# Bias and maximum in one VectorE pass, and each head's values product behind the next head's scores

### Which function is being tuned?

```python
DIFF_HEADS = 8; DIFF_DH = 64; Q_BLOCK = 128
# per block of 128 queries, both maps m of every head h
s = einsum('bqhmd,bkhmd->bhmqk', qi, k_new) * DIFF_DH ** -0.5
s = s + bias[rel_bucket]                    # T5 bias, by head
s = where(kpos <= pi, s, -inf)
a = softmax(s)
w = a[:, :, 0] - lam * a[:, :, 1]
o = einsum('bhqk,bkhe->bqhe', w, v_new)
```

### What does the change do?

The queries are scaled by `DH ** -0.5` as they leave PSUM, so scores, the biases of the new tokens and their maximum need no scale later; the scaling of the bias table `RBX` and one step of the new tokens' softmax go. In the prompt heads one `tensor_tensor_reduce` per map writes the negated sum of scores and bias strip and, beside it, its minimum, which is the negated maximum; the separate maximum over both maps goes, and the exponential reads with scale -1. Each map now has its own signal to ScalarE. A head's values product moves from the end of its fourth block to behind the page pair of the next head's first block, and its copy out of PSUM with it; the last head's stays last.

```diff
-                    pe.wait_ge(ss_ready, 2 * (n - 1))
+                    pe.wait_ge(mx_ready, 2 * (n - 1))
...
+            def values(h):
+
+                pe.wait_ge(wt_ready, TB * (h + 1))
+                if h:
+                    pe.wait_ge(of_ready, h)
+                for q in range(TB):
+                    for kb in range(q + 1):
+                        mm = pe.matmul(PS[:, 7, q * P:(q + 1) * P], VTOK[:, kb, h * P:(h + 1) * P],
+                                       WT[:, turned_at(q) + kb * P:turned_at(q) + (kb + 1) * P],
+                                       start=(kb == 0), stop=(kb == q))
+                mm.then_inc(pv_done, 1)
...
                 v_pair(h, qb)
+                if h and qb == 0:
+                    values(h - 1)
                 pe.wait_ge(ww_ready, n + 1)
...
-                if qb == TB - 1:
-
-                    pe.wait_ge(wt_ready, n + 1)
-                    if h:
-                        pe.wait_ge(of_ready, h)
...
+            values(NH - 1)
...
-                                           tile_ps(c), ACT.Copy)
+                                           tile_ps(c), ACT.Copy, scale=DH ** -0.5)
...
-                act.wait_ge(mx_ready, n + 1)
                 for m in range(2):
+                    act.wait_ge(mx_ready, 2 * n + m + 1)
                     act.activation(SS[n % 3][:, m, 0:kw], SS[n % 3][:, m, 0:kw], ACT.Exp, bias=ST[:, o + m:o + m + 1],
-                                   accum_out=ST[:, o + 2 + m:o + 3 + m]).then_inc(ex_ready, 1)
+                                   scale=-1.0, accum_out=ST[:, o + 2 + m:o + 3 + m]).then_inc(ex_ready, 1)
+
+            def values_out(h):
+
+                act.wait_ge(pv_done, h + 1)
+                act.activation(OF[:, h, 0:SEQ], PS[:, 7, :], ACT.Copy).then_inc(of_ready, 1)
...
-            dve.wait_ge(bias_loaded, 32)
-            dve.tensor_scalar(RBX[:, :], RBX[:, :], DH ** 0.5, None, ALU.mult).then_inc(rbx_ready, 1)
...
-                dve.tensor_scalar(NMAX1, NEWS, -1.0, NMAX, ALU.mult, ALU.min).then_inc(soft_step, 1)
-                step(2)
-                dve.tensor_scalar(SHIFT, NMAX1, DH ** -0.5, None, ALU.mult).then_inc(shift_ready, 1)
+                dve.tensor_scalar(SHIFT, NEWS, -1.0, NMAX, ALU.mult, ALU.min).then_inc(shift_ready, 1)
...
-                    dve.scalar_tensor_tensor(ss[:, m, 0:kw], PS[:, (4, 2)[n % 2] + m, 0:kw], DH ** -0.5,
-                                             STRIP[:, h % 2, j0:j0 + kw], ALU.mult, ALU.add).then_inc(ss_ready, 1)
-                dve.wait_ge(ss_ready, 2 * n + 2)
-                dve.tensor_reduce(ST[:, 8 * (n % 2):8 * (n % 2) + 2], ss[:, :, 0:kw], AX.X, ALU.max, negate=True
-                                  ).then_inc(mx_ready, 1)
+                    o = 8 * (n % 2) + m
+                    dve.tensor_tensor_reduce(ss[:, m, 0:kw], PS[:, (4, 2)[n % 2] + m, 0:kw], STRIP[:, h % 2, SEQ - kw:SEQ],
+                                             -1.0, 3e38, ALU.add, ALU.min, ST[:, o:o + 1]).then_inc(mx_ready, 1)
```

More of the change, by code:

```diff
@@ L118, in trunk_kernel @@
         EPS_1, SUBG, NLAM, SIGN, NEWS = (COL[:, i:i + 1] for i in range(1, 6))
-        NMAX, NMAX1, SHIFT, SUM, OWN_EXP, TOTAL = (COL[:, i:i + 1] for i in range(10, 16))
+        NMAX, SHIFT, SUM, OWN_EXP, TOTAL = (COL[:, i:i + 1] for i in range(10, 15))
         DOT, EXPD = COL[:, 6:8], COL[:, 8:10]
@@ L293, in trunk_kernel @@
         bias_loaded = sem("bias_loaded")
-        rbx_ready = sem("rbx_ready")
         slot_step = sem("slot_step")
@@ L304, in trunk_kernel @@
         sc_done = sem("sc_done")
-        ss_ready = sem("ss_ready")
         mx_ready = sem("mx_ready")
@@ L552, in _ @@
                 if b >= 2:
-                    pool.wait_ge(ss_ready, 8 * (b - 1))
+                    pool.wait_ge(mx_ready, 8 * (b - 1))
                     pool.dma_start(STRIP[:, b % 2, :], strip(b)).then_inc(strip_loaded[b % 2], 16)
@@ L833, in _ @@
             pe.wait_ge(bias_loaded, 32)
-            pe.wait_ge(rbx_ready, 1)
             for g in range(2):
@@ L917, in _ @@
             pe.transpose(PS[:, 6, 0:P], OVR[:, :], IDN[:, :]).then_inc(ov_turned, 1)
-            pe.wait_ge(ss_ready, 8 * NH)
+            pe.wait_ge(mx_ready, 2 * TB * NH)
             pe.wait_ge(wt_ready, 4 * NH)
@@ L1210, in _ @@
                     act.activation(SCA[:, :], PS[:, 0:2, :].rearrange("p g c -> p (g c)"), ACT.Exp, bias=SHIFT,
-                                   scale=DH ** -0.5, accum_out=SUM).then_inc(dec_exp, 1)
-                    act.activation(OWN_EXP, NEWS, ACT.Exp, bias=SHIFT, scale=DH ** -0.5).then_inc(dec_exp, 1)
+                                   accum_out=SUM).then_inc(dec_exp, 1)
+                    act.activation(OWN_EXP, NEWS, ACT.Exp, bias=SHIFT).then_inc(dec_exp, 1)
             def exps(n):
@@ L1226, in _ @@
                     exps(n + 1)
+                if h and qb == 0:
+                    values_out(h - 1)
                 act.wait_ge(wtr_done, n + 1)
@@ L1229, in _ @@
                                ).then_inc(wt_ready, 1)
-                if qb == TB - 1:
-                    act.wait_ge(pv_done, h + 1)
-                    act.activation(OF[:, h, 0:SEQ], PS[:, 7, :], ACT.Copy).then_inc(of_ready, 1)
+            values_out(NH - 1)
             act.wait_ge(k_out, 16 * 4)
@@ L1639, in decode_weights @@
                 dve.wait_ge(news_ready, 1)
-                dve.tensor_scalar(NMAX1, NEWS, -1.0, NMAX, ALU.mult, ALU.min).then_inc(soft_step, 1)
-                step(2)
-                dve.tensor_scalar(SHIFT, NMAX1, DH ** -0.5, None, ALU.mult).then_inc(shift_ready, 1)
+                dve.tensor_scalar(SHIFT, NEWS, -1.0, NMAX, ALU.mult, ALU.min).then_inc(shift_ready, 1)
                 dve.wait_ge(dec_exp, 2)
                 dve.tensor_tensor(TOTAL, SUM, OWN_EXP, ALU.add).then_inc(soft_step, 1)
+                step(2)
+                dve.reciprocal(TOTAL, TOTAL).then_inc(soft_step, 1)
                 step(3)
-                dve.reciprocal(TOTAL, TOTAL).then_inc(soft_step, 1)
+                dve.tensor_tensor(TOTAL, TOTAL, SIGN, ALU.mult).then_inc(soft_step, 1)
                 step(4)
-                dve.tensor_tensor(TOTAL, TOTAL, SIGN, ALU.mult).then_inc(soft_step, 1)
-                step(5)
                 dve.tensor_scalar(COMB[:, :], ROWS[:, 0:PAIRS], TOTAL, None, ALU.mult).then_inc(comb_ready, 1)
@@ L1678, in biased @@
                 kw = (qb + 1) * P
-                j0 = SEQ - kw
                 ss = SS[n % 3]
```

### What did one profiled run look like?

How to read it: one execution, slowest core, us unless ns; L and a number is a source line. 1 busy time by engine, 2 the same in 40 slices (tenths; PEclk the granted TensorE clock), 3 DMA queues, 4 the chain that set the end, 5 groups by cost and what they waited for, 6 DMA issues and landing times.

```text
span 2518.4 us, 45051 instructions
## 1 busy us (share of the span) xinstructions
PE 2397.9 (95%) x19415; PEld 2266.4 (90%) x19415; DVE 1031.7 (41%) x1237; ACT 821.9 (33%) x1032; POOL 74.3 (3%) x151
## 2 busy tenths in 40 slices
PE   8999999999999999999999999998998789999995
PEld 8999998898897989999999999998884478999995
DVE  3333336445355552332453333434127765323243
ACT  4332123444446342222133222223124444222222
POOL 1000000101101000000000000000001000000000
PEclk9999999999999999999999999999999889999998
DMA  5422222536445212222212222233887711222220
GB/s 172 121 98 83 93 93 105 186 136 238 162 154 193 84 68 100 83 98 81 93 63 100 100 83 89 84 107 134 340 329 275 273 63 69 84 100 83 92 88 40
DMA packets 62163, 317.22 MB, mean 126 GB/s; under 512 B 7674, under 2 KB 7722, under 8 KB 40530
## 3 DMA queue, kind: packets, MB, share of 16 engines
q1 hardware_dynamic: 45506, 258.00, 28.5%
q0 software_dynamic: 16528, 57.35, 7.0%
HBM read 287.37 MB, written 27.95 MB: 125 GB/s over the span
## 4 chain that ended last, share of the span: by engine, by line
PE 86%; DVE 6%; DMA 3%; ACT 2%; issue 1%; SPq 1%; POOL 0%; DVEq 0%; ACTq 0%; POOLq 0%
PE PS L614 69%; PE PS L599 8%; DMA WR<-w_in 2%; PE PS L770 1%; PE PS L777 1%; PE PS L662 1%; PE PS L910 1%; DMA KPG<-cache_kt 1%; DVE SS L1688 1%; DVE X L1335 1%; DVE ST L1691 1%; PE PS L717 1%; PE PS L815 1%; PE PS L695 1%; DVE WL L1265 1%
## 5 line engine op out<-in xcount | busy, mean ns | idle before, releaser
L614 PE MATMUL PS<-XH,WH 128*128 128x260 f32 x3776 | 766.3, 284 | 4.8 <-DVE WL L1265 1.8
L614 PE MATMUL PS<-XH,WL 128*128 128x260 f32 x3776 | 760.7, 283 | 0.0
L614 PE MATMUL PS<-XL,WH 128*128 128x260 f32 x3776 | 759.3, 283 | 0.0
L1265 DVE TENSOR_TENSOR WL<-WR,WH 128x2048 fp32r<-128x2048 f32 x184 | 421.6, 2291 | 815.0 <-ACT WH L944 812.6
L614 PEld LDWEIGHTS PS<-XH,WH 128*128 128x128 f32 x3776 | 582.5, 188 | 16.2 <-issue 10.7
L614 PEld LDWEIGHTS PS<-XH,WL 128*128 128x128 f32 x3776 | 581.9, 188 | 0.0
L614 PEld LDWEIGHTS PS<-XL,WH 128*128 128x128 f32 x3776 | 580.6, 188 | 0.0
L944 ACT ACTIVATE WH<-WR 128x2048 fp32r<-128x2048 f32 x184 | 351.3, 1909 | 443.0 <-PE PS L614 315.5
L614 PE MATMUL PS<-HH,WH 128*128 128x260 f32 x1344 | 272.5, 284 | 5.5 <-DVE X L1274 5.5
L614 PE MATMUL PS<-HH,WL 128*128 128x260 f32 x1344 | 270.2, 282 | 0.0
L614 PE MATMUL PS<-HL,WH 128*128 128x260 f32 x1344 | 269.7, 282 | 0.0
(11 more groups left out here) (234 smaller groups left out, 1870.6 us busy)
## 6 DMA issues: line engine op xcount, KB each, us to landing
WR<-w_in SPq DMA_DIRECT2D x88, 1024.0 KB, 4.8
WR<-w_out SPq DMA_DIRECT2D x32, 1024.0 KB, 5.0
WR<-w_ret_in SPq DMA_DIRECT2D x24, 1024.0 KB, 4.8
SB<-state POOLq DMA_DIRECT2D x32, 512.0 KB, 5.4
state_s<-SB POOLq DMA_DIRECT2D x32, 512.0 KB, 5.2
PG<-cache_kt SPq DMA_DIRECT2D x32, 512.0 KB, 4.9
KPG<-cache_kt SPq DMA_DIRECT2D x32, 512.0 KB, 7.6
PG<-cache_v SPq DMA_DIRECT2D x32, 512.0 KB, 5.0
```

The lines of the kernel that those rows point to most:

```text
L614: mm = pe.matmul(PS[:, base + 2 * c + h, 0:HALF], w[:, r, k, c * P:c * P + P], tile(a, k0 + k, h), start=(first and k == 0 and n == 0), st ...
L1265: dve.tensor_tensor(WL[:, r, :, :], WR[:, r, :, :], WH[:, r, :, :].bitcast(F32), ALU.subtract).then_inc(lo_ready, 1)
```

### How long did it take before?

| what | before |
|---|---|
| time, median of three | 2520.43 us |
| profiled execution | 2520.2 us, span 2518.4 us |
| busy: TensorE / VectorE / ScalarE | 95% / 41% / 33% |
| granted clock, mean of the span | 0.978 |
| chain that ended last: TensorE / VectorE / DMA | 86% / 6% / 3% |

### What happened to the run time?

Faster: a run takes 1.5% less time than it did.

The changed kernel takes 2481.43 us (median of four runs, 2480.08 to 2482.51) against 2518.88 us of the kernel before in the same comparison: a ratio of 0.9852 (95% interval 0.984 to 0.9864), 37.5 us less. The profiled execution has a span of 2480.7 us.

What follows compares the result with a forecast made beforehand. VectorE's chain paced the prompt heads, with TensorE and page loads as next limit; 16 us from six heads, nothing from the first and about 1 us from the last stretch, about 16.5 us in sum, gave 2504 us, range 2495 to 2512.

Steps and rivals of the forecast that it cites:

- What bounds the loop: Loop over the eight prompt heads: VectorE's chain paces the steady heads, 14.9 us each; TensorE and page loads limit next.
- The new period of about 12.2 us: Six steady prompt heads: TensorE and page loads together set about 12.2 us a head, giving 6 x 2.7 = 16 us.
- The first head gives nothing: First prompt head: no gain, because its DMA share is already 0.98.
- the last stretch: Serial tail of the prompt-head loop: about 1 us gained, the last maximum, less whatever page waits take back.
- The 14.9 us from which the prediction started: Six steady prompt heads before the change: 89.6 us from 1918.6 to 2008.2 us, 14.9 us each.
- The dropped scaling of the bias table is worth tenths of a microsecond: Outside the main terms: dropping the scaling of bias table and decode shift gains tenths of a microsecond.
- the sum of the two halves: VectorE's chain per head: without maximum and values product, a 14.1 us head would be 8.3; limited to about 12.2 us.
- 3.3 us for the maximum: VectorE's chain in the prompt heads: the separate maximum goes, 26.2 us over 32 blocks, 3.3 us per head.
- 2.5 for the moved values product: Prompt heads: values product moves behind scores already issued, so 2.5 us or more per head leaves VectorE's chain.

### Why was the prediction wrong?

The main cause of the 37.5 us: in the kernel before, VectorE's chain of work paced each prompt head, 14.1 us and in two heads 16.6 us, and the change shortens it twice until TensorE is the limit, at 11.0 us a head with hardly any idle time. With the two VectorE passes and the old place of the values product put back, everything else as changed, the kernel took 2511.15 us against 2481.43: the loop is worth 29.7 us. Another 7.3 to 7.9 us come from a wait ahead of the loop that fell with the scaling of the bias table: with a pass over that table put back alone the kernel took 2489.32 us against 2481.43. The prediction had the direction and the mechanism in the loop, and said 2504 us, 16.5 us less, with a lower bound of 2495. Of the 21 us that it missed, about 6.5 lie in the period of the steady heads, about 5 in the first and the last head, and 7 to 9 at the bias table.

- **What bounds the loop: right.** VectorE's chain was named as the pace, the fused pass (bias and maximum in one pass per map) as costing what the bias pass cost (28.8 against 28.3 us, measured), and TensorE as the next limit.
- **The new period of about 12.2 us: too long.** The prediction let TensorE and the page loads set it together. TensorE's own 11.3 us was the better number: a head took 11.0 us once the waits were gone. The page loads did not bound it: the prediction multiplied the DMA share by the length of a head, 0.79 to 0.91 of 14.1 us, and took the product as time that the bytes need. But 4.45 MB (316 GB/s in 14.08 us) occupied 0.88 of a head, 12.4 us, before, and 4.42 MB (402 GB/s in 11.0 us) occupied 0.99 of a head, 10.9 us, after; other stretches reached 416 GB/s. In the kernel before, the queue that issues the page loads waited 34.0 us between 1900 and 1990 us for TensorE to release page slots, so the loads came no faster than TensorE let them. In the changed kernel TensorE waited about 1 us in all for pages of values. The mean of the second to the seventh head went from 14.9 to 11.2 us: 22.6 us and not 16.
- **"The first head gives nothing", the last stretch "about 1 us": mis-sized.** Cut at the first bias pass of a head, they gave 0.9 and 4.8 us. The first head had 0.96 as its DMA share before and 0.97 after, but TensorE was also busy 9.6 of its 10.4 us at a granted clock of 0.54; whether the loads or the clock holds it, no run here separates. Of the last stretch's 4.8 us, 2.1 are the last values product: 4.65 us before at a granted clock of 0.51, and 2.51 us after at 1.00.
- **The clock: inside a mean for the heads, left out at the end.** The 14.9 us from which the prediction started hold two heads of 16.6 us at a granted clock of 0.79, 2.5 us longer each than those of 14.1 us; setting 12.2 us against all six counted on their full clock without saying so. For the last values product nothing was counted. In the changed kernel, and in the two runs with one half of the loop's change put back (11.88 and 12.45 us a head), the second to the seventh head have a granted clock of 1.00; with both halves back, heads of 16.64 us at 0.79 return. Why two of the heads fell and the others did not is not shown. These two heads and the last values product make 7 of the loop's 28.3 us between the two traces.
- **"The dropped scaling of the bias table is worth tenths of a microsecond": wrong.** The pass itself is 0.2 us. But TensorE's first work behind the query projection waited for it, and it stood in VectorE's order behind a weight split of 2.29 us, which itself had to wait for a ScalarE pass of 1.91 us. TensorE idled 5.1 us; the bias product and the first key pages then took 9.98 us (3.75 + 6.23) at a mean granted clock of 0.55, where they take 5.54 us (1.95 + 3.59) in the changed kernel, behind a wait of 0.8 us. That the place and not the pass cost is shown by a run with the pass two weight splits earlier: 2483.42 us, the changed kernel's time within the interval.
- **Cutting the sum of the two halves by a floor: right in form.** The prediction added 3.3 us for the maximum and 2.5 for the moved values product and then let the next limit cut the sum. With the fused pass alone the loop gains 24.9 us, with the moved values product alone 21.5, with both 29.7: each alone takes most of the slack above TensorE's floor, and the second one adds 5 to 8 us.

On the rate of the loads: the Trainium skill, HBM Reference, section Specifications (TRN2), says that a core streaming alone measures about 425 GB/s, well above its share of 358 GB/s with both cores of a pair running. The trace agrees, with 401 to 416 GB/s in four heads of the changed kernel on one core; 364 GB/s, the largest rate quoted from before, was no ceiling.

### What carries over to other kernels?

A tiny instruction on a helper engine is priced by what stands ahead of it in that engine's order and by who waits for it, not by its length: look at the idle time that a group's row puts down to it. A floor is taken from the busy time of the engine that will be the limit; a DMA busy share times a period is not such a floor while the loads are spaced out by what they wait for. Where two parts of a change shorten the same chain, cap their sum by the next engine's busy time. Look at the granted clock of every stretch, the last one too: what returns to full clock is a term of its own.

### What was not expected of the hardware?

- The fused pass shows as one custom VectorE instruction per map and an accumulator read of 83 ns. The Trainium skill, VectorE: DVE Perf Modes, section "Two Vector instructions with no wait between them", describes such an operation as two instructions, the main one and the accumulator read; the trace agrees (64 of each). The read starts together with the next pass, so it adds next to nothing here.
- The DMA share in the profile passes 1: 1.03 at 416 GB/s, and nearly the same bytes per head show a smaller occupied time (10.9 against 12.4 us) when they come faster. Why is not shown.
- After 5.1 us without TensorE work the next 10 us ran at a mean granted clock of 0.55, close to the lower of its two levels (1.2 of 2.4 GHz); with the pass over the bias table put back it was 0.69. The lost time, 7.3 to 8.7 us, is about one and a half times the wait itself.
